# Attention of 24 pairs of heads: turning, copies and value products lag the scores by four steps in place of two

### Which function is being tuned?

```python
def gqa_attend(q, k, v, dist, valid, slopes):
    s = jnp.einsum('...tgrd,...kgd->...grtk', q, k) * (HEAD_DIM ** -0.5)
    s = s - slopes[:, :, None, None] * dist[..., None, None, :, :]
    p = masked_softmax(s, valid[..., None, None, :, :])
    return jnp.einsum('...grtk,...kgd->...tgrd', p, v), p
...
    gates = jax.nn.sigmoid(gl.astype(F32)).reshape(n, t, NSA_KV_HEADS, NSA_REP, 3)
    o = gates[..., 0:1] * o_cmp + gates[..., 1:2] * o_slc + gates[..., 2:3] * o_win
```

### Which lines change?

The lag between a pair's scores and its turning becomes a constant, `LAG`, and goes from 2 steps to 4, on PE (`turn`, `values`) and on ACT (copies). The slots of `S_` go from 4 to 6, and the three things that lie in them at first move to the last three slots. The sample steps, `copy_out` and the ends of the loops move with the lag.

```diff
--- before.py
+++ after.py
@@ -963,15 +963,15 @@
                 cst = sb(ctx, "cst", [128, 2, NQ * HEADS])
                 PcT = sb(ctx, "PcT", [128, NQ, 3, 128])
                 kdiag = sb(ctx, "kdiag", [128, 2, 2, 32])
-                SB = 4
+                SB, LAG = 6, 4
                 S = sb(ctx, "S_", [128, SB, 4, 512])
                 PT = sb(ctx, "PT_", [128, 2, 2, 512])
                 st = sb(ctx, "st_", [128, SB, 8])
 
                 slot = lambda i: S[:, i, :, :].rearrange("p j c -> p (j c)")
-                cbias = slot(1)[:, 0:NQ * HEADS * 32].rearrange("p (i h c) -> p i h c", i=NQ, h=HEADS)
-                bias = slot(2)[:, 0:NCOL]
-                SS = slot(3)[:, 0:NCOL]
+                cbias = slot(SB - 3)[:, 0:NQ * HEADS * 32].rearrange("p (i h c) -> p i h c", i=NQ, h=HEADS)
+                bias = slot(SB - 2)[:, 0:NCOL]
+                SS = slot(SB - 1)[:, 0:NCOL]
                 dist = rstd[:, 0:512]
                 Pc = mix[:, 5:8, :].rearrange("p k t -> p (k t)")[:, 0:NQ * HEADS * 32]\
                     .rearrange("p (i h c) -> p i h c", i=NQ, h=HEADS)
@@ -999,7 +999,7 @@
                 width = lambda w: 128 * (PAIRS[w][2] + 1)
                 head = lambda gp, r, g2: (gp * REP + r) * 2 + g2
                 gate_col = lambda gp, r, g2, b: 9 * (2 * gp + g2) + 3 * r + b
-                EVENT = {NQ * e + 8: e for e in range(NS // 2)}
+                EVENT = {NQ * e + 6 + LAG: e for e in range(NS // 2)}
 
                 with nc.Block(no_gpsimd_drain=True) as block:
                     @block.sync
@@ -1133,11 +1133,11 @@
                             mm = pe.transpose(P[0:n, 4 + i // 4, i % 4 * 128:i % 4 * 128 + 128], SS[:, c:c + n],
                                               ident[:, :])
                         mm.then_inc(pturned, 1)
-                        for w in range(1, NP + 2):
+                        for w in range(1, NP + LAG):
                             if w + 1 < NP:
                                 scores(w + 1)
-                            if w >= 2:
-                                for v in (2 * w - 4, 2 * w - 3):
+                            if w >= LAG:
+                                for v in (2 * (w - LAG), 2 * (w - LAG) + 1):
                                     turn(v)
                                     if v:
                                         values(v - 1)
@@ -1185,12 +1185,12 @@
                         step(act.activation(SPT[0:NC_S, 12, :], P[0:NC_S, 7, 0:128], ACT.Copy))
                         act.activation(SPT[0:NS, 13:15, :], P[0:NS, 7, 128:384].rearrange("p (b c) -> p b c", b=2),
                                        ACT.Copy).then_inc(pt_ready, 1)
-                        for w in range(1, NP + 2):
+                        for w in range(1, NP + LAG):
                             if w < NP:
                                 exps(w)
-                            if w >= 2:
-                                for v in (2 * w - 4, 2 * w - 3):
-                                    n = width(w - 2)
+                            if w >= LAG:
+                                for v in (2 * (w - LAG), 2 * (w - LAG) + 1):
+                                    n = width(w - LAG)
                                     if v >= 2:
                                         act.wait_ge(v_done, v - 1)
                                     for g2 in range(2):
@@ -1339,14 +1339,15 @@
                         dve.wait_ge(exp_done, 3)
                         scale(2, True).then_inc(p_ready, 1)
                         dve.wait_ge(osb_zero, 1)
-                        for w in range(1, NP + 1):
+                        for w in range(1, NP + LAG):
                             if w < NP:
                                 bias_and_maximum(w)
-                            factors(w - 1)
+                            if w <= NP:
+                                factors(w - 1)
                             if w - 1 in EVENT:
                                 take_samples(EVENT[w - 1])
-                            if w >= NQ + 3 and (w - 3) % NQ == 0:
-                                copy_out((w - 3) // NQ - 1)
+                            if w >= NQ + 1 + LAG and (w - 1 - LAG) % NQ == 0:
+                                copy_out((w - 1 - LAG) // NQ - 1)
                         dve.wait_ge(pv_read, NS // 2)
                         dve.sem_inc(osb_ready, 1)
                         copy_out(NP // NQ - 1)
```

### What did one profiled run look like?

The page is one execution under the profiler, slowest core; times in us unless marked ns, Lnnn a source line. Parts: engine busy times, 40 slices in busy tenths (PEclk is TensorE's granted clock), DMA queues, the critical chain, the costliest instruction groups (busy, mean ns, idle before and its releaser), DMA issues. The chain is left out here.

```text
span 2346.6 us, 49698 instructions
## 1 busy us (share of the span) xinstructions
PE 2059.2 (88%) x22599; PEld 1874.4 (80%) x22599; DVE 856.2 (36%) x1125; ACT 608.1 (26%) x956; POOL 713.1 (30%) x308
## 2 busy tenths in 40 slices
PE   6995999578799999999698886999775699999998
PEld 6973878456599999999487764999724599999998
DVE  2004000556554103323622215555388654014243
ACT  3220000255533213323222221222101233123222
POOL 2410000054533443433122212333172233333332
PEclk9985799689899999999788865999987799999999
DMA  4105475305422222222112000000011122322220
GB/s 173 55 1 205 143 218 158 107 4 154 152 90 100 90 90 91 90 91 90 55 37 73 18 13 11 4 4 4 30 68 45 36 90 100 105 85 97 92 73 37
DMA packets 88815, 186.54 MB, mean 79 GB/s; under 512 B 7256, under 2 KB 66528, under 8 KB 74524
## 3 DMA queue, kind: packets, MB, share of 16 engines
q1 hardware_dynamic: 88604, 183.35, 23.5%
HBM read 167.08 MB, written 16.25 MB: 78 GB/s over the span
## 5 line engine op out<-in xcount | busy, mean ns | idle before, releaser
L257 POOL TENSOR_TENSOR ws_t<-ring,ws_t 128x2048 fp32r<-128x2048 f32 x82 | 377.4, 4602 | 604.2 <-ACT ws_t L251 604.2
L234 PE MATMUL P<-hidh,ws_t 128*128 128x260 f32 x2688 | 439.1, 285 | 24.3 <-DVE hidl L270 24.3
L234 PE MATMUL P<-uh,ws_t 128*128 128x260 f32 x2560 | 416.7, 284 | 6.4 <-DVE ul L326 6.4
L234 PEld LDWEIGHTS P<-hidh,ws_t 128*128 128x128 f32 x2688 | 374.1, 191 | 25.6 <-issue 21.3
L234 PEld LDWEIGHTS P<-uh,ws_t 128*128 128x128 f32 x2560 | 353.7, 189 | 7.6 <-DVE ul L326 7.1
L234 PE MATMUL P<-hidl,ws_t 128*128 128x260 f32 x1344 | 272.8, 285 | 0.0
L234 PE MATMUL P<-ul,ws_t 128*128 128x260 f32 x1280 | 258.3, 283 | 0.0
L251 ACT ACTIVATE ws_t<-ring 128x2048 fp32r<-128x2048 f32 x82 | 156.6, 1910 | 292.3 <-PE P L234 286.6
L234 PEld LDWEIGHTS P<-hidl,ws_t 128*128 128x128 f32 x1344 | 209.2, 191 | 0.0
L1210 POOL TENSOR_SCALAR S_<-S_,st_ 128x512 f32<-128x512 f32 (+3 forms) x72 | 81.3, 1142 | 412.6 <-DVE st_ L1316 412.6
L234 PEld LDWEIGHTS P<-ul,ws_t 128*128 128x128 f32 x1280 | 197.6, 189 | 0.0
(11 more groups left out here) (336 smaller groups left out, 3135.7 us busy)
## 6 DMA issues: line engine op xcount, KB each, us to landing
ring<-in_weights SPq DMA_DIRECT2D x104, 1024.0 KB, 4.9
ring<-in_rows SPq DMA_DIRECT2D x32, 384.0 KB, 4.4
raw<-in_rows SPq DMA_DIRECT2D x32, 384.0 KB, 5.0
ring<-in_cv_slc SPq DMA_DIRECT2D x64, 128.0 KB, 2.1
cw<-in_cmp_w SPq DMA_DIRECT2D x1, 4096.0 KB
ring<-in_win_v SPq DMA_DIRECT2D x8, 512.0 KB, 4.8
out_win_v<-ring SPq DMA_DIRECT2D x8, 512.0 KB, 4.0
out_kv<-Z SPq DMA_DIRECT2D x1, 3120.0 KB, 11.1
```

Of the source, the lines that this page charges most:

```text
L234: mm = pe.matmul(P[:, n // 2 % 2 * 4 + 2 * m + hf, 0:HT], w, xs[:, i * nk + k, hf * HT:(hf + 1) * HT], start=first_k and w is wh and xs is xh,
L257: pool.tensor_tensor(ws[:, u % 2, 1, :], ring[:, u % RING, :], ws[:, u % 2, 0, :].bitcast(F32), ALU.subtract).then_inc(wsplit_ready, 1)
```

### How long did it take before?

| | us |
|---|---|
| median of 3 runs | 2350.22 (2348.18 to 2354.27) |
| the profiled execution | 2348.34 |
| its span, first to last instruction | 2346.6 |
| TensorE busy in the span | 2059.2 (88%) |
| DVE / ACT / POOL busy | 856.2 / 608.1 / 713.1 |
| mean granted clock of TensorE, share of full | 0.904 |

### Faster or slower?

Change in run time: +0.24%.

The median with the change is 2356.54 us (20 runs, 2346.24 to 2361.26), against 2349.98 for the kernel before (20 runs, 2346.6 to 2354.27): a ratio of 1.0024, 95% interval 1.0014 to 1.0034. The change makes the kernel slower by a quarter of a percent: 5.6 us by the ratio, 6.6 by the medians. The interval leaves out 1, so with 20 runs of each a change of 0.24% can be told from none; the prediction had put that limit at 0.3%. The profiled execution took 2354.46 us, its span 2352.7 against 2346.6.

The account below looks back on a forecast made before the run. TensorE was taken as held by chains from a pair's scores through DVE and ACT to the copy behind its exponentials. Fill -1.5, drain +7.0, clock 0 sum to +5.5 us on 2350.22: 2355.7 us, range 2346 to 2364.

Parts of the forecast that it names:

- The cause of the waits: Attention stage: TensorE's waits of 3.5 and 0.85 us come from ACT's copy queued behind exponentials, not from POOL.
- The loop is kept whole: Attention stage: same loop terms in another order, period not shortened; waits move from 3.5 + 0.85 to 2.7 + 1.8 us.
- The fill: Where the loop fills: scores(4) start 4.6 us earlier, then slower work at half clock; net -1.5 us.
- The drain: Where the loop runs empty: pairs 19 and 20 are also left, without scores beside them, 2.93 + 4.06: +7.0 us.
- The clock: TensorE's clock falls mostly after the 2.7 us wait, not after 1.8; same 2.2 us per period, difference 0.
- The sample step: TensorE's sample step in the loop: a whole one was taken as 4.1 us, from a second half of 2.04.
- The period's own sign: Time between sample steps stays 28 to 29 us; 30 or more would show the clock falling twice per period.
- rival 1: TensorE's clock falls after both waits per period: up to +8.8 us on the sum, 2360 to 2364 us; chance 0.22.
- Six slots, POOL, SP, weights: Attention stage: no new wait from the slots, POOL's two extra steps not needed, later loads and weights cost 0.
- rival 4: Last loads or weights come late and hold the next stage's first product: 3 to 8 us more, 2361; chance 0.08.
- Rival 2: TensorE's clock stays up, waits being spread as 2.7 and 1.8 us: -8.8 us, 2347 us; chance 0.15.
- Rival 3: POOL caused TensorE's waits, which go; period falls to 22.2 us, 2330 us in all; chance 0.05.

Follow-up runs that it names:

- lag 3: The change with a lag of three steps and five slots in place of four and six: 2333.62 us, ratio 0.9923 to the kernel before.
- the last experiment: The change with DVE's maxima over the newer half of the keys only, for pairs wider than 128: 2345.10 us, ratio 0.9978 to the kernel before.
- the kernels without the waits: ACT's exponentials put between the copies of the two halves, on the change (lag 4) and with lag 2 and four slots: 2331.64 and 2325.13 us.
- the kernel with the best time: The kernel before (lag 2, four slots) with ACT's exponentials between the copies of the two halves: 2325.13 us, ratio 0.9878.

### Why was the prediction right, point by point?

The forecast was 2355.7 us, the measurement 2356.54; the way and the mechanism held. That the totals agree within 1 us is in part luck. In the two profiled executions the parts add up to +8.4 us where +5.5 was forecast, and single runs of the change spread over 15 us. By its steps:

- **The cause of the waits.** ACT's copy behind the exponentials, against the name in the list of waits. Shown by less POOL work (nothing moves, and the record names ACT) and by the copies taken forward (the waits go).
- **The loop is kept whole.** The waits were forecast as 2.7 and 1.8 us and measured as 2.75 and 1.61. That the loop's terms set the period was shown from three sides: other pairs in it (lag 3), the sample step out of it, DVE's link shorter.
- **The fill, -1.5 us**: measured -1.8. Scores(4) start 3.79 us after scores(3) (481.80 against 478.01), forecast 3.80, and take 3.77 us at half clock, forecast 3.5.
- **The drain, +7.0 us.** The +7.3 above holds a fourth period too, 27.44 us (596.17 to 623.61) against 27.73 before (592.66 to 620.39). What comes after it takes 17.51 us (623.61 to 641.12) in place of 9.94: +7.6, of which 0.56 is a stop at 625.19 for which the profile shows no releaser. The rest is the forecast's 7.0. The price of the lag without waits, 6.5 us, is near the two terms together (5.5).
- **The clock, 0**: this is the term that was off. Three periods take 2.9 us more than before. That the clock mostly falls after the wait of 2.7 and not after that of 1.8 was forecast rightly, three falls in four; what failed is that a fall costs the same 2.2 us in both kernels. Read from TensorE's rows over the three periods, the turnings and products right after the long wait lose 3.4 us to the half clock in the kernel before (384 pair, 8.10 us in place of 4.74) and 4.0 with the change (512 pair, 10.10 in place of 6.06). The chain of the 384 pair behind them, 8.4 us each time before, becomes 9.05, 9.44 and 8.27, since the scores that it begins with now run partly at half clock: 1.6 us more. For example 547.54 to 551.31 is 3.77 us in place of 2.02, and the scores after it take 2.71 in place of 1.56. These two make 2.3 of the 2.9.
- **The sample step** should have made up for it, since it now stands at full clock, and did not: its three instances take 15.5 us together, 15.25 before. The forecast took 4.1 us for one at full clock, twice the half in the earlier trace rows. The step at 531.98 ran at full clock (granted 1.00) and took 5.26 us, with a stop of 0.98 us in it (536.38) for which the profile shows no releaser; the four of the kernel before, which begin at half clock, take 5.04 (520.66 to 525.70), 5.26 (from 549.22), 4.95 and 4.44. Whether these would have been faster at full clock is not known: steps at full clock take 4.0 to 4.2 us in some of the kernels above and over 5 in others. No experiment held the clock alone.
- **The period's own sign.** The prediction took a period of 30 us or more as a sign of rival 1. One of the three is 30.38, with a single fall of the clock in it: the sign was drawn too close.
- **Six slots, POOL, SP, weights: 0.** The slots were tested alone. The first product of the next stage starts 9.21 us after the last transposes in both kernels (650.33 against 641.12, 639.54 against 630.33), released by DVE. So the weights hold up nothing, and rival 4 is out.
- **Rival 2, the clock stays up**, and with it the rule of the Trainium skill ("TensorE: Matmul & The Clock Gate", "Why this matters for your kernels"): in the trace after, three of four idle gaps of 2.75 us are followed by a granted clock of 0.50, one is not. As a rule about these gaps it is too mild by this trace. Rival 1 (a fall after both waits) did not happen: 1.00 after the waits of 1.61 us. But the reason that the prediction gave, the length of the gap, is not borne out: after the gaps of 1.69 us in the last experiment the clock fell three times in four. That 1.61 us went without a fall may be luck.
- **Rival 3, POOL** is out. Its price was taken as some 20 us, and the kernels without the waits did gain 19 and 26 us, by another way.

### What carries over to other kernels?

A pipeline's lag decides nothing by itself: what counts is what is queued ahead of the instruction that the bottleneck waits for. Before lengthening a lag, follow one wait back through the queues, see which loop it closes, and ask whether the new order changes any member of it; here a move of two lines on ACT, with the old lag and four slots, gave 26 us by the medians (ratio 0.9878), while the longer lag cost 6.5. In a list of waits the releaser is the semaphore that came last by the record: compare when the named engine's own product for this very tile ended, and if it was long ago, look for another.

### What did the runs show of the hardware that was not expected?

TensorE often stops for about 1 us inside a sample step, 120 small products of 64 columns in a row (some 240 records in the trace), when it runs at full clock: 0.98 us at 536.38 in the change, 1.61 us in the kernel with the best time (536.06). The profile calls it issue, with no releaser. The two middle steps of the kernel before, which begin at half clock, show none, and take as long. The last sample step of the fastest kernel ran at full clock, shows none either and takes 4.0 us, so it is no property of the products alone. What holds TensorE there was not tested and stays open; a step of small products should not be costed by its clock alone.

The other is the placing of the fall of the clock: idle gaps of the same length, 2.75 us, were followed by half clock three times and by full clock once, within one execution. Gaps of 1.69 us, in the kernel with the maxima of half the keys, did the same, while the gaps of 1.61 us in the change were never followed by half clock. The length of a gap alone does not tell; in these traces its cost is a chance, not a number.
